# A 12-layer transformer stack in split fp32: gate and up products with the high and low activations side by side

## The chip, the cores and the metric

The kernel runs on one core of a Trainium2 chip. The metric is the device time of one execution in microseconds (us). Before the change it is 2021.1 us, the median of three runs (2020.7 to 2021.57).

## What is computed

Two blocks of two layers each work on 256 tokens of width 1024. Every layer has three sublayers: a feed-forward network, a mixer and a second feed-forward network (FFN), each with an RMS norm ahead of it, one behind it, and a residual sum. There are eight FFNs in all, and the mixers are one retention, one latent attention and two stick-breaking attentions. The change touches the FFN alone:

```python
def swiglu(h, w_gu, w_down):
    g, u = jnp.split(h @ w_gu, 2, axis=-1)
    return (jax.nn.silu(g) * u) @ w_down

x = x + FFN_RES_WEIGHT * rms_norm(swiglu(rms_norm(x, ng[0]), ffn_w_gu[l, 0], ffn_w_down[l, 0]), ng[1])
```

The width of gate and up is 2816. Everything is fp32.

## The kernel before

**Split products.** A weight or an activation in fp32 is split into a high part (rounded to the type fp32r) and a low part (what is left). TensorE multiplies in fp32r, and a product is the sum of three passes: high by high, low by high and high by low. ScalarE makes the high part of a weight slot (`high`, line 890, `w_hi<-raw`), VectorE the low part (`low`, line 1227, `w_lo<-raw,w_hi`). A slot is a piece of weights of 128 x 2048, 1 MB, and a ring of three slots is fed by SyncE's DMAs. A slot is loaded again once its low part is made, and its high part is made again once TensorE has used it (`slot_done`).

**The FFN.** The 2816 columns are cut into 11 chunks of 256. Each chunk has a gate slot, an up slot and a down slot. Below, G, U and D with a number stand for TensorE's work on these slots, with chunk 0 first. G0 and U0 are done by `first_slots` with tokens as rows, and G1 to G10 and U1 to U10 by `gemm_cols` (line 420 and `cols_of`, lines 409 to 411) with the 256 tokens as columns: two column tiles of 128 weights, eight tiles of the inner dimension and three passes, 48 matmuls of 256 columns. D is `gemm_down` (line 488), 24 matmuls of 512 columns into `down[0]` and `down[1]`, which sum over all chunks.

**The order on TensorE in an FFN:** G0 and U0, a small spread of the row scales (line 485), G1, U1, D0, then a loop whose eight passes each do G(i+1), D(i), U(i+1), and then the tail: G10, U10 and `down_tail` (D9 and D10 for the first 128 tokens, then both for the rest). G writes `bank0`, U writes `bank1`.

**Between the products.** For each chunk VectorE scales the gate by the row scales (`gate`, line 1393), ScalarE takes its silu (line 1034), VectorE scales again (`gate_scale`, line 1399) and multiplies by up (`product`, line 1406). ScalarE makes the high part of the result (`act_high`, line 1038) and VectorE the low part (`act_low`, line 1410), which releases D (`act_lo_done`). ScalarE and VectorE run these in a written order, between the splitting of three weight slots per chunk. Each engine takes its own instructions strictly in order, and semaphores join them.

**Behind an FFN** comes `between`: the norm of the result, the update of x, the next norm, its transposes into `bank6` and `bank7`, and the next sublayer's first slots. In the first FFN ScalarE also makes sine and decay tables (`tables`, lines 1018 to 1024) between the loop and the tail.

Of the kernel before, what the change touches and what calls it, by code (L numbers as in the profile page):

```python
# [17 lines left out]
P = 128  # L18
S = 256
# [6 lines left out]
RING = 3  # L26
# [71 lines left out]
def build(nc, ins, out):  # L98
# [3 lines left out]
    with ctx:  # L102
# [10 lines left out]
        h_hi = sb("h_hi", [P, KD, S], f32r)  # L113
        h_lo = sb("h_lo", [P, KD, S], f32r)
# [54 lines left out]
        offsets = af.take(2, 2 * S)  # L169

# [33 lines left out]
        bank0, bank1 = ps("bank0", 512), ps("bank1", 512)  # L204
        down = [ps("down0", 1024), ps("down1", 1024)]
        bank6, bank7 = ps("bank6", 512), ps("bank7", 512)
# [16 lines left out]
        diag_ready, row_mm, row_ready = sem("diag_ready"), sem("row_mm"), sem("row_ready")  # L223
        gate_out, gate_scaled, trig_scaled = sem("gate_out"), sem("gate_scaled"), sem("trig_scaled")
# [170 lines left out]
        def _(pe):  # L395
# [79 lines left out]
            def spread_scale(u):  # L475

                pe.wait_ge(diag_ready, ROWS_BEFORE[u] + 1)
                for t in range(T):
                    last = mm(bank7[:, t * P:(t + 1) * P], cst("ones"), row_diag[:, t, :], start=True, stop=True)
                last.then_inc(row_mm, 1)  # L480
# [141 lines left out]
            for u, kind in enumerate(SUBLAYERS):  # L622
                b = first_slot[u]
                if kind == "ffn":
                    e, g0 = CHUNKS * ffns, (CHUNKS - 1) * ffns
                    first_slots(u + 1, [(b, bank0), (b + 1, bank1)], second=lambda: pe.wait_ge(evac, evacs[0]))
                    spread_scale(u)

                    def chunk(n, i, at=None):

                        pe.wait_ge(gate_out, g0 + i)
                        gemm_cols(n, bank0, at)
                        pe.wait_ge(act_lo_done, e + 1 + i)
                        gemm_down(n + 1, 0, False, at + 1)
                        gemm_cols(n + 2, bank1, at + 2)


                    pe.wait_ge(silu_done, e + 1)
                    gemm_cols(b + 2, bank0)
                    pe.wait_ge(prod_done, e + 1)  # L640
                    for j in range(2):
                        for t in range(T):
                            last = tr(bank6[:, j * S + t * P:j * S + (t + 1) * P], act[:, t * SC + j * P:t * SC + (j + 1) * P], ident)
                    last.then_inc(act_turned, 1)
                    gemm_cols(b + 3, bank1)
                    pe.wait_ge(act_lo_done, e + 1)
                    gemm_down(b + 4, 2, True)
                    with pe.Fori(1, CHUNKS - TAIL) as i:
                        chunk(b + 2, i, at=b + 2 + 3 * i)
                    n = b + 2 + 3 * (CHUNKS - TAIL)  # L650
                    for i in range(CHUNKS - TAIL + 1, CHUNKS):
                        pe.wait_ge(gate_out, g0 + i - 1)
                        gemm_cols(n, bank0)
                        pe.wait_ge(prod_done, e + i)
                        gemm_cols(n + 1, bank1)
# [201 lines left out]
        def _(sc):  # L857
# [47 lines left out]
            def row_copy():  # L905

                rows[0] += 1
                sc.wait_ge(row_mm, rows[0])
                act_fn(row_scale[:, :], bank7[:, 0:S], ACT.Copy).then_inc(row_ready, 1)
# [117 lines left out]
            for u, kind in enumerate(SUBLAYERS):  # L1027
                b = first_slot[u]
                if kind == "ffn":
                    e, g0 = CHUNKS * ffns, (CHUNKS - 1) * ffns  # L1030

                    def silu(i):
                        sc.wait_ge(gate_out, g0 + i)
                        act_fn(silu_g, silu_g, ACT.Silu).then_inc(silu_done, 1)
# [14 lines left out]
                    high(b + 4)  # L1049
                    silu(1)  # L1050
                    sc.wait_ge(act_turned, ffns + 1)
                    act_fn(m_hi[:, 2:4, :], bank6[:, :].rearrange("p (a b) -> p a b", a=2), ACT.Copy).then_inc(act_hi_done, 1)
                    high(b + 5)
                    high(b + 6)
                    act_high(1)
                    high(b + 7)
                    with sc.Fori(1, CHUNKS - TAIL) as i:
                        high(b + 5, b + 5 + 3 * i, (i, b + 5))
                        silu(i + 1)
                        high(b + 6, b + 6 + 3 * i, (i, b + 6))  # L1060
                        act_high(i + 1)
# [4 lines left out]
                    for i in range(1, TAIL):  # L1066
                        high(n + 3)
                        silu(CHUNKS - TAIL + i)
                        act_high(CHUNKS - TAIL + i, 2 * i)
# [149 lines left out]
        def _(ve):  # L1219
# [163 lines left out]
            for u, kind in enumerate(SUBLAYERS):  # L1383
                b = first_slot[u]
                if kind == "ffn":
                    e, g0 = CHUNKS * ffns, (CHUNKS - 1) * ffns

                    def gate(i, n):

                        ve.wait_ge(slot_done, n)  # L1390
                        ve.wait_ge(row_ready, ROWS_BEFORE[u] + 1)
                        ve.wait_ge(prod_done, e + i)
                        v.tensor_tensor(silu_g.rearrange("p (a b) -> p a b", a=2), bank0[:, :].rearrange("p (a b) -> p a b", a=2),  # L1393
                                        row_scale[:, :].unsqueeze(1).broadcast_to([P, 2, S]), ALU.mult).then_inc(gate_out, 1)
# [20 lines left out]
                    for t in range(T):  # L1415
# [5 lines left out]
                    gate(1, b + 3)  # L1421
                    ve.wait_ge(act_hi_done, e + 1)
                    v.tensor_tensor(m_lo[:, 2:4, :], bank6[:, :].rearrange("p (a b) -> p a b", a=2),
                                    m_hi[:, 2:4, :].bitcast(f32), ALU.subtract).then_inc(act_lo_done, 1)
                    low(b + 5)
                    gate_scale(1)
                    product(1, b + 4)
# [5 lines left out]
                    with ve.Fori(1, CHUNKS - TAIL) as i:  # L1433
                        gate(i + 1, b + 3 + 3 * i)
# [3 lines left out]
                        product(i + 1, b + 5 + 3 * i)  # L1438
# [3 lines left out]
                    for i in range(1, TAIL):  # L1442
                        gate(CHUNKS - TAIL + i, n + 1)
                        low(n + 3)
                        gate_scale(CHUNKS - TAIL + i)
                        ve.wait_ge(act_lo_done, e + CHUNKS - TAIL + i)
                        product(CHUNKS - TAIL + i, n + 2)
# [356 lines left out]
```

## Time and profile before

| | |
|---|---|
| median of three runs | 2021.1 us |
| the profiled execution | 2021.38 us |
| its span, first to last instruction | 2019.6 us |
| mean granted clock of TensorE | 0.997 |
| TensorE matmul busy | 1972.3 us, 98% of the span |
| VectorE busy | 1207.8 us, 60% |
| ScalarE busy | 944.2 us, 47% |
| read from HBM | 354 MB, 176 GB/s over the span |

The page gives busy times by engine, then the chain of work that ended last. The time of one matmul in the trace reaches from its issue to its modelled end, and matmuls overlap. What a stream of them costs is read from the distance of their starts.

### The profile page before, as it was taken

How to read it: one execution, taken by the hardware profiler on the slowest of the kernel's cores; microseconds unless marked ns; L12 is line 12 of the kernel's file. 1: busy time of each engine (PE TensorE's matmuls, PEld its weight loads, DVE VectorE, ACT ScalarE, POOL GpSimd, SP SyncE). 2: the span in 40 equal slices, each digit the busy share in tenths (PEclk: the TensorE clock that was granted, in tenths of full speed). 3: DMA queues.
4: the chain of work that ended last, by engine and by line, in shares of the span. 5: the costliest groups of instructions: out<-in, count | busy, mean ns of one | idle time of the engine just before them, and what ended most of it. 6: DMA issues, size and time to landing. Idle time of an engine off the chain costs nothing.

```text
span 2019.6 us, 33423 instructions
## 1 busy us (share of the span) xinstructions
PE 1972.3 (98%) x13768; PEld 1828.3 (91%) x13768; DVE 1207.8 (60%) x1194; ACT 944.2 (47%) x1035; POOL 154.0 (8%) x149
## 2 busy tenths in 40 slices
PE   7999999999999997999999999999999999999998
PEld 6999899999999996899999999889999999989998
DVE  4755656655665566655565556665556556556555
ACT  5444654533443356543353345553345335555333
POOL 3500122000000000000000002100001000300000
PEclk9999999999999999999999999999999999999999
DMA  8655544555465552455565555255555555535553
GB/s 292 208 183 184 175 147 149 195 184 184 162 208 187 187 164 89 156 184 184 185 197 186 185 183 188 89 191 186 183 183 191 185 187 167 188 105 181 184 187 104
DMA packets 262269, 356.35 MB, mean 176 GB/s; under 512 B 9008, under 2 KB 230576, under 8 KB 262192
## 3 DMA queue, kind: packets, MB, share of 16 engines
q1 hardware_dynamic: 258592, 342.15, 51.9%
q0 software_dynamic: 3600, 13.11, 1.8%
q8 instruction: 56, 0.92, 0.2%
q14 instruction: 21, 0.17, 0.0%
HBM read 354.19 MB, written 1.05 MB: 176 GB/s over the span
## 4 chain that ended last, share of the span: by engine, by line
PE 83%; ACT 3%; DVE 1%; issue 1%; POOL 0%; DVEq 0%; POOLq 0%; ACTq 0%
PE down L488 24%; PE bank L409 15%; PE bank L411 15%; PE bank L410 15%; PE bank L447 2%; PE bank L456 2%; PE bank L448 2%; ACT w_hi L890 1%; PE down L766 1%; PE down L767 0%; ACT h_hi L917 0%; ACT junk L929 0%; PE bank L528 0%; PE bank L554 0%; PE down L538 0%
## 5 line engine op out<-in xcount | busy, mean ns | idle before, releaser
L1227 DVE TENSOR_TENSOR w_lo<-raw,w_hi 128x2048 fp32r<-128x2048 f32 x311 | 712.9, 2295 | 411.6 <-ACT w_hi L890 411.2
L890 ACT ACTIVATE w_hi<-raw 128x2048 fp32r<-128x2048 f32 x322 | 615.5, 1912 | 491.1 <-PE down L488 249.9
L409 PE MATMUL bank<-h_hi,w_hi 128*128 128x256 f32 x2944 | 836.3, 284 | 0.0
L411 PE MATMUL bank<-h_hi,w_lo 128*128 128x256 f32 x2944 | 833.1, 283 | 0.0
L410 PE MATMUL bank<-h_lo,w_hi 128*128 128x256 f32 x2944 | 833.0, 283 | 0.0
L409 PEld LDWEIGHTS bank<-h_hi,w_hi 128*128 128x128 f32 x2944 | 564.7, 192 | 6.7 <-issue 2.9
L410 PEld LDWEIGHTS bank<-h_lo,w_hi 128*128 128x128 f32 x2944 | 564.7, 192 | 2.8
L411 PEld LDWEIGHTS bank<-h_hi,w_lo 128*128 128x128 f32 x2944 | 564.7, 192 | 0.0
L488 PE MATMUL down<-w_hi,m_hi 128*128 128x512 f32 x832 | 267.4, 393 | 0.7 <-DVE m_lo L1410 0.7
L488 PE MATMUL down<-w_lo,m_hi 128*128 128x512 f32 x832 | 264.8, 390 | 0.0
L488 PE MATMUL down<-w_hi,m_lo 128*128 128x512 f32 x832 | 264.4, 390 | 0.0
L1038 ACT ACTIVATE m_hi<-big 128x512 fp32r<-128x512 f32 x80 | 50.4, 630 | 322.7 <-DVE big L1406 322.7
L488 PEld LDWEIGHTS down<-w_hi,m_lo 128*128 128x128 f32 x832 | 156.2, 188 | 33.3
L488 PEld LDWEIGHTS down<-w_lo,m_hi 128*128 128x128 f32 x832 | 156.3, 188 | 33.1
L488 PEld LDWEIGHTS down<-w_hi,m_hi 128*128 128x128 f32 x832 | 150.7, 189 | 27.9 <-issue 2.2
L1696 POOL TENSOR_TENSOR stat<-stat,const 128x1 f32<-128x1 f32 x24 | 13.2, 552 | 1496.5 <-ACT stat L872 1496.5
L1406 DVE TENSOR_TENSOR big<-bank,big 128x512 f32<-128x512 f32 x80 | 55.3, 692 | 103.3 <-PE bank L411 103.0
L447 PE MATMUL bank<-w_hi,h_hi 128*128 128x256 f32 x384 | 95.8, 287 | 15.5 <-DVE h_lo L1266 15.4
L448 PE MATMUL bank<-w_hi,h_lo 128*128 128x256 f32 x384 | 94.0, 283 | 0.0
L447 PEld LDWEIGHTS bank<-w_hi,h_hi 128*128 128x128 f32 x384 | 73.3, 191 | 20.5 <-issue 20.2
L1410 DVE TENSOR_TENSOR m_lo<-big,m_hi 128x512 fp32r<-128x512 f32 x80 | 55.3, 692 | 50.2 <-ACT m_hi L1038 50.2
L1393 DVE TENSOR_TENSOR big<-bank,row_scale 128x512 f32<-128x512 f32 x80 | 55.3, 692 | 40.0 <-PE bank L411 39.5
(218 smaller groups left out, 1472.2 us busy)
## 6 DMA issues: line engine op xcount, KB each, us to landing
raw<-in_ffn_w_gu SPq DMA_DIRECT2D x88, 1024.0 KB, 5.1
raw<-in_ffn_w_down SPq DMA_DIRECT2D x88, 1024.0 KB, 5.0
raw<-in_ffn_w_gate SPq DMA_DIRECT2D x44, 1024.0 KB, 5.3
raw<-in_ffn_w_up SPq DMA_DIRECT2D x44, 1024.0 KB, 5.3
raw<-in_w_in SPq DMA_DIRECT2D x20, 1024.0 KB, 5.1
raw<-in_ret_w_in SPq DMA_DIRECT2D x13, 1024.0 KB, 5.3
raw<-in_w_o SPq DMA_DIRECT2D x8, 1024.0 KB, 5.1
raw<-in_w_out SPq DMA_DIRECT2D x8, 1024.0 KB, 4.9
```

Source lines behind the costliest of these rows:

```text
L409: mm(o, w_hi[:, r, c:c + P], hi[:, k, :], start=(k == 0), stop=False)
L410: mm(o, w_hi[:, r, c:c + P], lo[:, k, :], start=False, stop=False)
L411: last = mm(o, w_lo[:, r, c:c + P], hi[:, k, :], start=False, stop=(k == KD - 1))
L447: mm(o, hi[:, k, ts], w_hi[:, n % RING, c:c + SC], start=(k == 0), stop=False)
L448: mm(o, lo[:, k, ts], w_hi[:, n % RING, c:c + SC], start=False, stop=False)
L488: last = mm(down[t][:, c * 512:(c + 1) * 512], a[:, k0 + j, ts], w[:, r, j * D + c * 512:j * D + (c + 1) * 512], start=(first and j == 0 a ...
L890: act_fn(w_hi[:, r, :], raw[:, r, :], ACT.Copy).then_inc(hi_ready, 1)
L1038: act_fn(m_hi[:, k0:k0 + 2, :], act.rearrange("p (a b) -> p a b", a=2), ACT.Copy).then_inc(act_hi_done, 1)
L1227: v.tensor_tensor(w_lo[:, r, :], raw[:, r, :], w_hi[:, r, :].bitcast(f32), ALU.subtract).then_inc(lo_ready, 1)
L1393: v.tensor_tensor(silu_g.rearrange("p (a b) -> p a b", a=2), bank0[:, :].rearrange("p (a b) -> p a b", a=2), row_scale[:, :].unsqueeze(1). ...
L1406: v.tensor_tensor(act, bank1[:, :], silu_g, ALU.mult).then_inc(prod_done, 1)
L1410: v.tensor_tensor(m_lo[:, k0:k0 + 2, :], act.rearrange("p (a b) -> p a b", a=2), m_hi[:, k0:k0 + 2, :].bitcast(f32), ALU.subtract).then_in ...
```

## The change

`gemm_pair` takes the place of `gemm_cols` for G1 to G10 and U1 to U10. The high and low activations `h_hi` and `h_lo` become two halves of one tensor `h_both`, so that for each tile of weights the high part meets both in one matmul of 512 columns (line 436 of the changed kernel), and the low part meets the high activations in one of 256 columns (lines 435 and 438). Each column tile now has a bank of its own, of which columns 0 to 255 hold high by high and low by high-activation products, and columns 256 to 511 the product with the low activations. So a gate or an up result takes two banks: `gate_banks` (formerly bank6 and bank7) and `up_banks` (formerly bank0 and bank1).

The two halves are added outside TensorE. ScalarE copies the side halves to `gate_side` or `up_side` (`side`), and VectorE adds them to the main halves, in `gate` ahead of the scaling by the row scales, and in `product` ahead of the product with the gate. So ScalarE has two operations more per chunk, VectorE two, and there are four new semaphores. The spread row scales go to `down[0]` and chunk 0's transposes to `down[1]`, since bank6 and bank7 are taken. TensorE's wait for `silu_done` ahead of G1 goes. Its wait for the bank of U becomes one for `up_out`, the add in `product`. At the FFN's head `act_low` of chunk 0 now stands ahead of `gate(1)`, and ScalarE's copy for chunk 0 ahead of `silu(1)`.

```diff
-        h_hi = sb("h_hi", [P, KD, S], f32r)
-        h_lo = sb("h_lo", [P, KD, S], f32r)
+        h_both = sb("h_both", [P, KD, 2, S], f32r)
+        h_hi, h_lo = h_both[:, :, 0, :], h_both[:, :, 1, :]
...
+        up_banks = ps("up_banks", 1024)
         down = [ps("down0", 1024), ps("down1", 1024)]
-        bank6, bank7 = ps("bank6", 512), ps("bank7", 512)
+        gate_banks = ps("gate_banks", 1024)
+        gate_parts = gate_banks[:, :].rearrange("p (a b c) -> p a b c", a=2, b=2)
+        up_parts = up_banks[:, :].rearrange("p (a b c) -> p a b c", a=2, b=2)
+        row_bank, turn_bank = down[0][:, 0:S], down[1][:, 0:512]
...
+            def gemm_pair(n, banks, at=None):
+                take(n, at)
+                r = n % RING
+                for j in range(2):
+                    both, one = banks[:, j * 2 * S:(j + 1) * 2 * S], banks[:, j * 2 * S:j * 2 * S + S]
+                    for k in range(KD):
+                        c = k * SC + j * P
+                        h = h_both[:, k, :, :].rearrange("p a b -> p (a b)")
+                        if k == KD - 1:
+                            mm(one, w_lo[:, r, c:c + P], h_hi[:, k, :], start=False, stop=False, skip_group_check=True)
+                        last = mm(both, w_hi[:, r, c:c + P], h, start=(k == 0), stop=(k == KD - 1), skip_group_check=True)
+                        if k < KD - 1:
+                            mm(one, w_lo[:, r, c:c + P], h_hi[:, k, :], start=False, stop=False, skip_group_check=True)
+                last.then_inc(slot_done, 1)
...
                     def chunk(n, i, at=None):
                         pe.wait_ge(gate_out, g0 + i)
-                        gemm_cols(n, bank0, at)
+                        gemm_pair(n, gate_banks, at)
                         pe.wait_ge(act_lo_done, e + 1 + i)
                         gemm_down(n + 1, 0, False, at + 1)
-                        gemm_cols(n + 2, bank1, at + 2)
+                        pe.wait_ge(up_out, g0 + i)
+                        gemm_pair(n + 2, up_banks, at + 2)
-                    pe.wait_ge(silu_done, e + 1)
-                    gemm_cols(b + 2, bank0)
+                    gemm_pair(b + 2, gate_banks)
...
+                    def side(parts, dst, s, n):
+                        sc.wait_ge(slot_done, n)
+                        act_fn(dst, parts[:, :, 1, :], ACT.Copy).then_inc(s, 1)
...
-                    def gate(i, n):
-                        ve.wait_ge(slot_done, n)
+                    def gate(i):
+                        ve.wait_ge(gate_side_out, g0 + i)
+                        ve.wait_ge(prod_done, e + i)
+                        sums = silu_g.rearrange("p (a b) -> p a b", a=2)
+                        v.tensor_tensor(sums, gate_parts[:, :, 0, :], gate_side, ALU.add).then_inc(gate_summed, 1)
+                        ve.wait_ge(gate_summed, g0 + i)
                         ve.wait_ge(row_ready, ROWS_BEFORE[u] + 1)
+                        v.tensor_tensor(sums, sums, row_scale[:, :].unsqueeze(1).broadcast_to([P, 2, S]), ALU.mult).then_inc(gate_out, 1)
...
-                    def product(i, n):
+                    def product(i):
+                        ve.wait_ge(up_side_out, g0 + i)
+                        ve.wait_ge(act_lo_done, e + i)
+                        sums = act.rearrange("p (a b) -> p a b", a=2)
+                        v.tensor_tensor(sums, up_parts[:, :, 0, :], up_side, ALU.add).then_inc(up_out, 1)
+                        ve.wait_ge(up_out, g0 + i)
                         ve.wait_ge(gate_scaled, g0 + i)
-                        ve.wait_ge(slot_done, n)
-                        v.tensor_tensor(act, bank1[:, :], silu_g, ALU.mult).then_inc(prod_done, 1)
+                        v.tensor_tensor(act, act, silu_g, ALU.mult).then_inc(prod_done, 1)
```

TensorE, the start of G in the FFN's loop, before: three passes of 256 columns per weight tile.

```order
L400 ISA [waits gate_out]
L409 MATMUL bank<-h_hi,w_hi 128x256 [waits lo_ready]
L410 MATMUL bank<-h_lo,w_hi 128x256
L411 MATMUL bank<-h_hi,w_lo 128x256
L409 MATMUL bank<-h_hi,w_hi 128x256
L410 MATMUL bank<-h_lo,w_hi 128x256
L411 MATMUL bank<-h_hi,w_lo 128x256
```

The same place with the change:

```order
L407 ISA [waits gate_out]
L436 MATMUL gate_banks<-h_both,w_hi 128x512 [waits lo_ready]
L438 MATMUL gate_banks<-h_both,w_lo 128x256
L436 MATMUL gate_banks<-h_both,w_hi 128x512
L438 MATMUL gate_banks<-h_both,w_lo 128x256
L436 MATMUL gate_banks<-h_both,w_hi 128x512
L438 MATMUL gate_banks<-h_both,w_lo 128x256
```

A wide matmul (512 columns) and a narrow one (256) now alternate, so a G or a U has 16 and 16 where it had 48; in each G and U they stand so but for the last tile of the inner dimension, where the narrow one comes first.

VectorE, the FFN's tail (chunk 10) before. `big` holds the gate, the activation and the side copies; the rows are `gate`, `low` of D10's weights, `gate_scale`, `product`, `act_low` and `low` of the next sublayer's first slot.

```order
L1393 TENSOR_TENSOR big<-bank,row_scale 128x512 [waits prod_done,row_ready,slot_done]
L1227 TENSOR_TENSOR w_lo<-raw,w_hi 128x2048 [waits hi_ready]
L1399 TENSOR_TENSOR big<-big,row_scale 128x512 [waits silu_done]
L1406 TENSOR_TENSOR big<-bank,big 128x512 [waits slot_done,gate_scaled,act_lo_done]
L1410 TENSOR_TENSOR m_lo<-big,m_hi 128x512 [waits act_hi_done]
L1227 TENSOR_TENSOR w_lo<-raw,w_hi 128x2048 [waits hi_ready]
```

The same place with the change:

```order
L1426 TENSOR_TENSOR big<-gate_banks,big 128x512 [waits prod_done,gate_side_out]
L1429 TENSOR_TENSOR big<-big,row_scale 128x512 [waits row_ready,gate_summed]
L1260 TENSOR_TENSOR w_lo<-raw,w_hi 128x2048 [waits hi_ready]
L1434 TENSOR_TENSOR big<-big,row_scale 128x512 [waits silu_done]
L1442 TENSOR_TENSOR big<-up_banks,big 128x512 [waits act_lo_done,up_side_out]
L1445 TENSOR_TENSOR big<-big 128x512 [waits gate_scaled,up_out]
L1449 TENSOR_TENSOR m_lo<-big,m_hi 128x512 [waits act_hi_done]
L1260 TENSOR_TENSOR w_lo<-raw,w_hi 128x2048 [waits hi_ready]
```

`gate` and `product` have each become an add and a product, and the adds wait for ScalarE (`gate_side_out`, `up_side_out`) where the operations before waited for TensorE (`slot_done`).

ScalarE, the first FFN between the loop and the tail's end, before: the decay table's load and exponential, `high` of D10's weights, the silu and its table load, `act_high`, and `high` of the next sublayer's first slot.

```order
L1024 ACT_TABLE_LOAD
L1024 ACTIVATE big<-big 128x3072 [waits expo_ready]
L890 ACTIVATE w_hi<-raw 128x2048 [waits slot_done,raw_in0]
L1034 ACT_TABLE_LOAD
L1034 ACTIVATE big<-big 128x512 [waits gate_out]
L1038 ACTIVATE m_hi<-big 128x512 [waits prod_done]
L890 ACTIVATE w_hi<-raw 128x2048 [waits slot_done,raw_in1]
```

The same place with the change:

```order
L1047 ACT_TABLE_LOAD
L1047 ACTIVATE big<-big 128x3072 [waits expo_ready]
L1057 ACTIVATE big<-gate_banks 128x512 [waits slot_done]
L913 ACTIVATE w_hi<-raw 128x2048 [waits slot_done,raw_in0]
L1061 ACT_TABLE_LOAD
L1061 ACTIVATE big<-big 128x512 [waits gate_out]
L1057 ACTIVATE big<-up_banks 128x512 [waits slot_done]
L1065 ACTIVATE m_hi<-big 128x512 [waits prod_done]
L913 ACTIVATE w_hi<-raw 128x2048 [waits slot_done,raw_in1]
```

The gate's side copy now stands between the decay table and `high`, and up's side copy between the silu and `act_high`.

## Rows read from the trace of the kernel before

**Rows 1.** The page's busy time by engine, and TensorE's granted clock by slice:

```profile
PE 1972.3 (98%) x13768; PEld 1828.3 (91%) x13768; DVE 1207.8 (60%) x1194; ACT 944.2 (47%) x1035; POOL 154.0 (8%) x149
...
PEclk9999999999999999999999999999999999999999
```

**Rows 2.** The page's chain that ended last, by engine:

```profile
PE 83%; ACT 3%; DVE 1%; issue 1%; POOL 0%; DVEq 0%; POOLq 0%; ACTq 0%
```

**Rows 3.** TensorE's waits: line, waited for, us in total, times, longest us:

```profile
PE bank L447 <- DVE h_lo L1266: 15.4, 12, 1.4
...
PE down L488 <- DVE m_lo L1410: 0.7, 1, 0.7
```

**Rows 4.** The chain in order of time: start us, us, what, second FFN:

```profile
498.30 5.47 PE down L488 x24
515.28 5.47 PE down L488 x24
538.02 8.20 PE down L488 x36
546.30 1.92 ACT w_hi L890
```

**Rows 5.** ScalarE's timeline, third FFN's head, a copy out of a bank:

```profile
571.75 0.58 ACT L1052 ACTIVATE m_hi<-bank 128x512 fp32r<-128x512 f32 x1
```

**Rows 6.** Timeline of one loop pass: start us, us, engine, line, operation, [idle before]:

```profile
509.56 0.69 DVE L1406 TENSOR_TENSOR big<-bank,big 128x512 f32<-128x512 f32 x1 [1.51 <-PE bank L411]
...
510.28 0.63 ACT L1038 ACTIVATE m_hi<-big 128x512 fp32r<-128x512 f32 x1 [4.56 <-DVE big L1406]
...
510.82 1.90 ACT L890 ACTIVATE w_hi<-raw 128x2048 fp32r<-128x2048 f32 x1
...
510.95 0.69 DVE L1410 TENSOR_TENSOR m_lo<-big,m_hi 128x512 fp32r<-128x512 f32 x1 [0.70 <-ACT m_hi L1038]
...
512.75 2.29 DVE L1227 TENSOR_TENSOR w_lo<-raw,w_hi 128x2048 fp32r<-128x2048 f32 x1 [1.11 <-ACT w_hi L890]
```

**Rows 7.** The page's DMA issues: count, KB each, median us from issue to landing:

```profile
raw<-in_ffn_w_gu SPq DMA_DIRECT2D x88, 1024.0 KB, 5.1
```

**Rows 8.** Timeline at the tail of the second FFN:

```profile
537.86 0.63 PE L488 MATMUL down<-w_hi,m_hi 128*128 128x512 f32 x2
538.16 0.69 DVE L1406 TENSOR_TENSOR big<-bank,big 128x512 f32<-128x512 f32 x1 [0.96 <-PE bank L411]
...
538.88 0.63 ACT L1038 ACTIVATE m_hi<-big 128x512 fp32r<-128x512 f32 x1 [4.09 <-DVE big L1406]
...
539.55 0.69 DVE L1410 TENSOR_TENSOR m_lo<-big,m_hi 128x512 fp32r<-128x512 f32 x1 [0.70 <-ACT m_hi L1038]
...
540.61 0.39 PE L488 MATMUL down<-w_hi,m_hi 128*128 128x512 f32 x1
```

**Rows 9.** Timeline at the tail of the first FFN, vector, scalar and tensor engine:

```profile
209.94 0.69 DVE L1406 TENSOR_TENSOR big<-bank,big 128x512 f32<-128x512 f32 x1 [1.51 <-PE bank L411]
...
213.01 0.42 ACT L1021 ACTIVATE trig<-big 128x288 f32<-128x288 f32 x1
...
215.08 2.77 ACT L1024 ACTIVATE big<-big 128x3072 f32<-128x3072 f32 x1
...
219.68 2.29 DVE L1227 TENSOR_TENSOR w_lo<-raw,w_hi 128x2048 fp32r<-128x2048 f32 x1 [3.29 <-ACT w_hi L890]
...
220.96 0.63 ACT L1034 ACTIVATE big<-big 128x512 f32<-128x512 f32 x1
...
222.67 0.69 DVE L1406 TENSOR_TENSOR big<-bank,big 128x512 f32<-128x512 f32 x1
...
223.55 0.61 PE L488 MATMUL down<-w_hi,m_lo 128*128 128x512 f32 x2
...
224.90 0.47 PE L488 MATMUL down<-w_hi,m_hi 128*128 128x512 f32 x1 [0.73 <-DVE m_lo L1410]
...
225.21 0.39 PE L488 MATMUL down<-w_lo,m_hi 128*128 128x512 f32 x1
```

More of the change, by code:

```diff
@@ L169, in build @@
         offsets = af.take(2, 2 * S)
+        gate_side, up_side = af.take(2, S), af.take(2, S)
         am = Area()
@@ L223, in build @@
         diag_ready, row_mm, row_ready = sem("diag_ready"), sem("row_mm"), sem("row_ready")
+        gate_side_out, gate_summed, up_side_out, up_out = (sem(n) for n in ("gate_side_out", "gate_summed", "up_side_out", "up_out"))
         gate_out, gate_scaled, trig_scaled = sem("gate_out"), sem("gate_scaled"), sem("trig_scaled")
@@ L478, in spread_scale @@
                 for t in range(T):
-                    last = mm(bank7[:, t * P:(t + 1) * P], cst("ones"), row_diag[:, t, :], start=True, stop=True)
+                    last = mm(row_bank[:, t * P:(t + 1) * P], cst("ones"), row_diag[:, t, :], start=True, stop=True)
                 last.then_inc(row_mm, 1)
@@ L642, in _ @@
                         for t in range(T):
-                            last = tr(bank6[:, j * S + t * P:j * S + (t + 1) * P], act[:, t * SC + j * P:t * SC + (j + 1) * P], ident)
+                            last = tr(turn_bank[:, j * S + t * P:j * S + (t + 1) * P], act[:, t * SC + j * P:t * SC + (j + 1) * P], ident)
                     last.then_inc(act_turned, 1)
-                    gemm_cols(b + 3, bank1)
+                    gemm_pair(b + 3, up_banks)
                     pe.wait_ge(act_lo_done, e + 1)
@@ L652, in _ @@
                         pe.wait_ge(gate_out, g0 + i - 1)
-                        gemm_cols(n, bank0)
-                        pe.wait_ge(prod_done, e + i)
-                        gemm_cols(n + 1, bank1)
+                        gemm_pair(n, gate_banks)
+                        pe.wait_ge(up_out, g0 + i - 1)
+                        gemm_pair(n + 1, up_banks)
                         n += 2
@@ L908, in row_copy @@
                 sc.wait_ge(row_mm, rows[0])
-                act_fn(row_scale[:, :], bank7[:, 0:S], ACT.Copy).then_inc(row_ready, 1)
+                act_fn(row_scale[:, :], row_bank, ACT.Copy).then_inc(row_ready, 1)
             rows = [0]
@@ L1049, in _ @@
                     high(b + 4)
+                    side(gate_parts, gate_side, gate_side_out, b + 3)
+                    sc.wait_ge(act_turned, ffns + 1)
+                    act_fn(m_hi[:, 2:4, :], turn_bank.rearrange("p (a b) -> p a b", a=2), ACT.Copy).then_inc(act_hi_done, 1)
                     silu(1)
-                    sc.wait_ge(act_turned, ffns + 1)
-                    act_fn(m_hi[:, 2:4, :], bank6[:, :].rearrange("p (a b) -> p a b", a=2), ACT.Copy).then_inc(act_hi_done, 1)
                     high(b + 5)
+                    side(up_parts, up_side, up_side_out, b + 4)
                     high(b + 6)
@@ L1057, in _ @@
                     with sc.Fori(1, CHUNKS - TAIL) as i:
+                        side(gate_parts, gate_side, gate_side_out, b + 3 + 3 * i)
                         high(b + 5, b + 5 + 3 * i, (i, b + 5))
@@ L1060, in _ @@
                         high(b + 6, b + 6 + 3 * i, (i, b + 6))
+                        side(up_parts, up_side, up_side_out, b + 5 + 3 * i)
                         act_high(i + 1)
@@ L1066, in _ @@
                     for i in range(1, TAIL):
+                        side(gate_parts, gate_side, gate_side_out, n + 1)
                         high(n + 3)
                         silu(CHUNKS - TAIL + i)
+                        side(up_parts, up_side, up_side_out, n + 2)
                         act_high(CHUNKS - TAIL + i, 2 * i)
@@ L1420, in _ @@
                     low(b + 4)
-                    gate(1, b + 3)
                     ve.wait_ge(act_hi_done, e + 1)
-                    v.tensor_tensor(m_lo[:, 2:4, :], bank6[:, :].rearrange("p (a b) -> p a b", a=2),
+                    v.tensor_tensor(m_lo[:, 2:4, :], turn_bank.rearrange("p (a b) -> p a b", a=2),
                                     m_hi[:, 2:4, :].bitcast(f32), ALU.subtract).then_inc(act_lo_done, 1)
+                    gate(1)
                     low(b + 5)
                     gate_scale(1)
-                    product(1, b + 4)
+                    product(1)
                     low(b + 6)
@@ L1433, in _ @@
                     with ve.Fori(1, CHUNKS - TAIL) as i:
-                        gate(i + 1, b + 3 + 3 * i)
+                        gate(i + 1)
                         low(b + 5, b + 5 + 3 * i)
@@ L1437, in _ @@
                         low(b + 6, b + 6 + 3 * i)
-                        product(i + 1, b + 5 + 3 * i)
+                        product(i + 1)
                         act_low(i + 1)
@@ L1442, in _ @@
                     for i in range(1, TAIL):
-                        gate(CHUNKS - TAIL + i, n + 1)
+                        gate(CHUNKS - TAIL + i)
                         low(n + 3)
                         gate_scale(CHUNKS - TAIL + i)
-                        ve.wait_ge(act_lo_done, e + CHUNKS - TAIL + i)
-                        product(CHUNKS - TAIL + i, n + 2)
+                        product(CHUNKS - TAIL + i)
                         act_low(CHUNKS - TAIL + i, 2 * i)
```

6 lines of the change are left out of this document (2 added, 4 removed).

## The prediction, made before the changed kernel ran

> **What bounds the kernel now.** I read the busy times first: matmuls fill 98% of the span, VectorE 60%, ScalarE 47%, and TensorE's granted clock is in the top tenth in every slice [rows 1]. It is 0.997 of the upper of the two levels (2.4 GHz) over the run, so no clock is to be won. Then the chain that ended last: TensorE holds 83% of it, ScalarE 3%, VectorE 1% [rows 2]. Then TensorE's waits: the only repeated one is at the borders between sublayers (15.4 us in 12 waits), and in all FFNs it waits once for an activation's low part, 0.7 us [rows 3]. So the FFN loop is bound by what TensorE is given, and a pass is worth what its matmuls cost.
>
> A pass takes 16.98 us, the distance of two D's in the chain [rows 4]. D has 24 matmuls of 512 columns in 5.47 us, 227.9 ns each. The other 11.51 us are G and U, 96 matmuls of 256 columns, 119.9 ns each. Two widths give two unknowns: 256 columns more cost 108.0 ns (0.422 ns a column), and a matmul costs 119.9 - 108.0 = 11.9 ns whatever its width. The change adds no column and takes none away: 768 per weight tile before and after. What it takes away is one matmul in three, that is, one fixed part.
>
> **The gain on TensorE.** A weight tile costs 3 x 119.9 = 359.7 ns now and 227.9 + 119.9 = 347.8 ns after, if a mixed stream costs what its widths cost in streams of their own. A G or U has 16 tiles, an FFN has 20 such G and U (10 each), there are 8 FFNs: 2560 tiles x 11.9 ns = 30.4 us. A G falls from 5.76 to 5.57 us and a pass to 16.60. No row shows the two widths in alternation, so I bound it: at worst the pair costs three equal passes (saving 0), at best it costs its 768 columns alone, 320 ns at 2.4 GHz (saving 39.7). I take 11.9, since both widths show the same fixed part beside much weight loading.
>
> The Trainium skill, "TensorE: Matmul & The Clock Gate", section on the back-to-back issue gap, gives a warm gap of N/2.4 + 2.5 ns, a fixed part of 2.5 ns. The rows disagree: 11.9. By 2.5 the gain would be 2560 x 2.5 = 6.4 us in place of 30.4.
>
> **What is added in the loop.** ScalarE gets two copies out of banks per chunk, at 0.58 us, the price of such a copy of 128x512 [rows 5]. VectorE gets two operations of 128x512 at 0.69 [rows 6]. Its load per pass becomes 3 x 2.29 + 6 x 0.69 = 11.0 us of 16.60. I count from the end of a U. Today the product starts at once (509.56) and `act_low` ends at 511.64, 2.1 us later [rows 6], while TensorE first wants it at the next D (515.28, [rows 4]), 5.7 us after U's end. With the change, copy, add and two hand-overs of 0.04 come ahead: 0.04 + 0.58 + 0.04 + 0.69 + 0.03 = 1.4 us, so `act_low` ends at 3.5, under a G of 5.57. Cover left: 2.1 us.
>
> Queued behind this on VectorE is the `low` of the slot that U freed; its ScalarE half starts right behind `act_high` [rows 6] and is 1.4 us later too. It ends at 6.9 and is wanted by the next U at 11.0. Behind it `gate`, now add and scaling, ends at 8.3; its bank is wanted by the next G at 16.6. The next `low` ends at 10.7 (wanted at 16.6), the one of D's slot at 15.3 (wanted at 22.2). The new wait for `up_out` ahead of U is met at 1.4, U starts at 11.0. SyncE's loads wait for `low`: the latest shift makes a load start at 6.9, it lands 5.1 us later [rows 7] at 12.0, and its `high` is not due before 19. So the loop pays nothing, and if the cover of 2.1 us were gone, each further microsecond would cost 1 us per pass. The head of the FFN is the same: `act_low` of chunk 0 has a U of 5.57 us over it, and dropping the wait for `silu_done` gains nothing, since no G or U is among TensorE's waits today; a matmul of theirs is line 409, and the list between the two rows shown has none [rows 3].
>
> **What is added at the tail.** Here the cover is short. Behind U10 stands only D9's first half, 12 matmuls: from 537.86 to 540.61, 2.75 us [rows 8]. U10's last result lies 0.16 behind D9's first issue, at 538.02. Today the product starts at 538.16, and `act_low` ends at 540.24, just ahead of D10 at 540.61. The first FFN shows what follows a late one: product at 222.67, D10 at 224.90, which is 2.23 us, and the first step of the stream is 0.31 in place of 0.23 (225.21) [rows 9]. With the change, the product starts 1.40 behind 538.02, D10 can start 1.40 + 2.23 = 3.63 behind it, and it would have started 2.59 behind it. So it is late by 1.04, with the slow first step 1.12 us. What follows hangs on it: ScalarE's `high` at 546.30 comes right behind the D's [rows 4], so the delay passes on whole. VectorE's `low` of the next slot is 1.3 us later, and the x update behind it also waits for D10's result, so it shifts about 1.1. In seven FFNs: 7 x 1.12 = 7.8 us.
>
> The first FFN is worse. The decay and sine tables sit on ScalarE ahead of the tail: they start 3.1 us after the product of chunk 9 (209.94 to 213.01) and end at 217.85, and the silu of chunk 10 only comes at 220.96 [rows 9]. Today D10 is late there by 224.90 - 224.00 = 0.9 us, since D9's last pair starts at 223.55 and takes 0.45. With the change, the chain ahead of the tables is longer by 1.36 (chunk 9's copy and add), the gate's copy adds 0.6 ahead of `high`, the `low` (219.68) and the rescaling behind it move with it, and the product has its add ahead (0.72): 2.68 later against U9's end. TensorE gets there 2 x 0.19 = 0.38 earlier. D10 is late by 0.9 + 3.06 = 4.0, so 3.1 us are added.
>
> **The sum:** -30.4 + 7.8 + 3.1 = -19.5 us. On the profiled execution (2021.38 us, with a span of 2019.6) that is 2001.9; it lies 0.3 above the median, so against 2021.1 it is 2001.6 us. I bound the terms, leaving the far ends of the pair's price to the rivals: a pair that saves 10 to 13 ns (25.6 to 33.3), some 1.5 ns about the rows' value, a tail of 0.8 to 1.6 us (5.6 to 11.2), the first FFN 2.5 to 4.5. That gives 1995.9 to 2011.2.
>
> **The rivals.**
>
> - *The mixed stream saves nothing (slower).* Place: each switch between widths in G and U. A wide matmul streams for 213 ns, a narrow one for 107, and the weights for the wide one must load under the narrow one. If the exchange costs what the saved pass cost, G and U keep their 5.76 us, and the tails remain: 2021.1 + 10.9 = 2032.0. It decides for slower from a saving under 10.9 / 2560 = 4.3 ns. Against it: at the switches between D and U today I see no extra step, and 256-column streams already load every tile under 107 ns. 9%. By the 2.5 ns of the skill's rule named above, the time would be 2021.1 - 6.4 + 10.9 = 2025.6, and it belongs to this case.
> - *The tails cost nothing.* The borders already hold waits of up to 1.4 us [rows 3]; if the late D10 only ate into these, the gain alone would stay: 2021.1 - 30.4 = 1990.7. Against it: the chain through `high` at 546.30 starts from D's own end [rows 4]. 8%.
> - *A new wait in the loop.* If copy and add held `act_low` up by 0.5 us beyond the cover in the 64 passes, 32 us come on: 2033.6. That needs 2.6 us more than the rows give. 3%.
> - *A mixed stream cheaper than its parts,* towards 320 ns a tile: 2021.1 - 2560 x 0.0397 + 10.9 = 1930.4 at the very best. Nothing in the rows points there. 2%.
> - *The change doesn't do what it says:* the rows of the order show 16 and 16 matmuls in place of 48 in each G and U. 1%.
>
> **How the numbers follow.** The forecast has 77%: 2001.6. The range reaches from the free tails (1990.5) to the forecast's upper bound (2011.0): about 85%, less the forecast's own fringe. A measurement here can tell about 0.2% (4 us) from no change. Faster by more: forecast, free tails and the cheap stream, 0.87 less a fringe, 0.86. Same: a saving near 4.3 ns, 0.04. Slower: 0.10.
>
> **What would show it.** In the profile after: passes of 16.60 us; wide and narrow starts 228 and 120 ns apart; a wait of D on `act_low` in all eight tails, about 0.9 us idle in seven and near 4 in the first; no wait on `up_out` or `gate_out`; TensorE's matmul count down by 2560. Wrong would be a tile of more than 355 ns, or waits for `act_low` within the loop.

## The result and the profile after

The changed kernel takes 2011.16 us (median of five runs, 2010.75 to 2012.5) beside 2021.1 us for the kernel before in the same runs. The ratio is 0.9955, with an interval of 0.9943 to 0.9966, so it is 9.9 us faster, where 19.5 were forecast. The profiled execution took 2010.94 us with a span of 2009.1, against 2019.6 before: 10.5 less.

The page: busy times, TensorE's granted clock, and the chain that ended last.

```profile
PE 1952.7 (97%) x11208; PEld 1690.2 (84%) x11208; DVE 1304.2 (65%) x1354; ACT 1039.0 (52%) x1195; POOL 155.9 (8%) x149
...
PEclk9999999999999999999999999999999999999999
...
PE 91%; ACT 5%; DVE 2%; issue 1%; DMA 0%; POOL 0%; DVEq 0%; SPq 0%; POOLq 0%; ACTq 0%
```

Against [rows 1] and [rows 2]: 2560 matmuls fewer, VectorE 96 us and ScalarE 95 us busier, and TensorE bounds the kernel as before. TensorE's waits, where [rows 3] had 0.7 us for D:

```profile
PE up_banks L470 <- DVE h_both L1299: 14.9, 11, 1.4
...
PE down L511 <- DVE m_lo L1449: 9.7, 8, 3.4
```

D now waits for the low activation in eight places, 9.7 us in all. No matmul of G1 to G10 or U1 to U10 (lines 435 to 438) is in the list, so neither `up_out` nor `gate_out` holds the loop up. The chain in order of time, answering to [rows 4]:

```profile
225.14 7.31 PE down L511 x24
...
498.20 5.45 PE down L511 x24
514.92 5.45 PE down L511 x24
540.90 5.71 PE down L511 x24
...
576.80 5.45 PE down L511 x24
...
730.90 5.71 PE down L511 x24
...
857.92 5.45 PE down L511 x24
```

A pass is 514.92 - 498.20 = 16.72 us, where 16.60 was forecast and 16.98 stood before. D takes 5.45 of it, which leaves 11.27 us for 32 tiles: **352.2 ns a tile**, not 347.8. TensorE's timeline shows where the other 4.4 ns sit:

```profile
375.97 0.40 PE L436 MATMUL gate_banks<-h_both,w_hi 128*128 128x512 f32 x1
376.21 0.28 PE L438 MATMUL gate_banks<-h_both,w_lo 128*128 128x256 f32 x1
376.32 0.40 PE L436 MATMUL gate_banks<-h_both,w_hi 128*128 128x512 f32 x1
376.55 0.28 PE L438 MATMUL gate_banks<-h_both,w_lo 128*128 128x256 f32 x1
376.67 0.40 PE L436 MATMUL gate_banks<-h_both,w_hi 128*128 128x512 f32 x1
```

From a wide start to the narrow one behind it are 0.24 and 0.23 us, from a narrow start to the next wide one 0.11 and 0.12: over a longer stretch about 235 and 117 ns, where streams of one width take 227 and 120.

The tail of the second FFN, beside [rows 8], with the chain of helpers ahead of D10:

```profile
537.11 0.62 PE L511 MATMUL down<-w_hi,m_hi 128*128 128x512 f32 x2
...
537.32 0.60 ACT L1057 ACTIVATE big<-up_banks 128x512 f32<-128x512 f32 x1 [2.44 <-PE up_banks L436]
...
537.95 0.69 DVE L1442 TENSOR_TENSOR big<-up_banks,big 128x512 f32<-128x512 f32 x1 [0.94 <-ACT big L1057]
...
538.67 0.69 DVE L1445 TENSOR_TENSOR big<-big 128x512 f32<-128x512 f32 x1
...
540.06 0.69 DVE L1449 TENSOR_TENSOR m_lo<-big,m_hi 128x512 fp32r<-128x512 f32 x1 [0.70 <-ACT m_hi L1065]
...
540.90 0.47 PE L511 MATMUL down<-w_hi,m_hi 128*128 128x512 f32 x1 [0.90 <-DVE m_lo L1449]
```

Copy, add, product, high and low part follow one another as forecast, and TensorE stands for 0.90 us. In a loop pass the same five operations begin at 492.60 and end at 496.03, 2.17 us ahead of the D at 498.20: the cover forecast at 2.1 us is there.

The tail of the first FFN, beside [rows 9]:

```profile
221.15 0.61 PE L511 MATMUL down<-w_hi,m_lo 128*128 128x512 f32 x2
225.14 0.47 PE L511 MATMUL down<-w_hi,m_hi 128*128 128x512 f32 x1 [3.37 <-DVE m_lo L1449]
225.45 0.39 PE L511 MATMUL down<-w_lo,m_hi 128*128 128x512 f32 x1
...
226.61 0.63 PE L511 MATMUL down<-w_hi,m_lo 128*128 128x512 f32 x1
227.03 0.63 PE L511 MATMUL down<-w_hi,m_hi 128*128 128x512 f32 x1
```

The wait of 3.37 us is followed by something that no row of before had in this place: from 226.18 on the starts lie 0.43 us apart, twice 0.227 less a little. The view by stretches gives busy times by engine and, ahead of the last two numbers (the DMA share and GB/s), the granted clock:

```profile
222.00:225.00 3.00, 0.00 (x0) 0.00 (x0) 2.27 (x4) 1.36 (x2) 0.00 (x0) 1.00 0.63 203
226.00:229.00 3.00, 3.00 (x9) 2.37 (x8) 2.89 (x2) 0.97 (x4) 0.00 (x0) 0.51 0.09 25
230.00:233.00 3.00, 3.00 (x15) 2.48 (x14) 2.23 (x4) 1.20 (x4) 0.57 (x1) 1.00 0.97 322
```

TensorE was idle up to 225.14 and then worked for about 1 us at full clock; from 226 to 229 its clock is at the lower level (1.2 GHz), and by 230, with TensorE busy all the while, it is back at 2.4. D10 takes 7.31 us there, against 5.74 before.

A last difference lies where the change does nothing, in the mixer behind the third FFN. The same stretch before, and then after:

```profile
782.00:790.00 8.00, 8.00 (x31) 6.68 (x31) 4.76 (x16) 3.73 (x13) 0.00 (x0) 0.66 0.26 85
```

```profile
782.00:790.00 8.00, 7.43 (x37) 5.61 (x36) 5.54 (x19) 5.40 (x20) 0.00 (x0) 1.00 0.10 36
```

Here it was the kernel before that ran at a lower clock. From the end of the third FFN's D10 to the next FFN's first D it needs 861.39 - 737.67 = 123.72 us (737.67 is the end of 8.20 us that begin at 729.47), the changed one 857.92 - 736.61 = 121.31. G1 and U1 explain 0.24 of that; some 2.2 us are the mixer's. In the profiles of all ten kernels in this document the stretch is shortest where the clock is 1.00 throughout it, in the changed kernel and in the run with wide ones first (121.2); where it falls, the stretch takes 1.3 to 3.8 us more, G1 and U1 apart. The changed kernel is thus a favoured one to compare with.

### The profile page after: what moved, and what is told of

Read it like the earlier page. It is cut to its first block, busy times and chain, and to the rows that moved or that the text cites. A ratio compares the mean times of both kernels' runs of the same rounds, so it can differ in the third digit from the quotient of the medians.

```text
span 2009.1 us, 28783 instructions
## 1 busy us (share of the span) xinstructions
PE 1952.7 (97%) x11208; PEld 1690.2 (84%) x11208; DVE 1304.2 (65%) x1354; ACT 1039.0 (52%) x1195; POOL 155.9 (8%) x149
## 4 chain that ended last, share of the span: by engine, by line
PE 91%; ACT 5%; DVE 2%; issue 1%; DMA 0%; POOL 0%; DVEq 0%; SPq 0%; POOLq 0%; ACTq 0%
PE down L511 26%; PE gate_banks L436 15%; PE up_banks L436 15%; PE up_banks L438 7%; PE gate_banks L438 7%; PE up_banks L470 3%; PE up_banks L479 3%; PE up_banks L471 3%; PE up_banks L416 2%; PE up_banks L417 2%; PE up_banks L418 2%; ACT w_hi L913 1%; PE up_banks L435 1%; PE gate_banks L435 1%; PE gate_banks L551 1%
## 5 line engine op out<-in xcount | busy, mean ns | idle before, releaser
L436 PE MATMUL gate_banks<-h_both,w_hi 128*128 128x512 f32 x1280 | 453.1, 398 | 0.0
L436 PE MATMUL up_banks<-h_both,w_hi 128*128 128x512 f32 x1280 | 452.7, 398 | 0.0
L438 PE MATMUL up_banks<-h_both,w_lo 128*128 128x256 f32 x1120 | 314.3, 281 | 0.0
L438 PE MATMUL gate_banks<-h_both,w_lo 128*128 128x256 f32 x1120 | 314.3, 281 | 0.0
L436 PEld LDWEIGHTS up_banks<-h_both,w_hi 128*128 128x128 f32 x1280 | 235.3, 188 | 45.9
L436 PEld LDWEIGHTS gate_banks<-h_both,w_hi 128*128 128x128 f32 x1280 | 235.3, 188 | 44.0
L438 PEld LDWEIGHTS gate_banks<-h_both,w_lo 128*128 128x128 f32 x1120 | 211.6, 189 | 6.7
L438 PEld LDWEIGHTS up_banks<-h_both,w_lo 128*128 128x128 f32 x1120 | 211.5, 189 | 6.2
L1442 DVE TENSOR_TENSOR big<-up_banks,big 128x512 f32<-128x512 f32 x80 | 55.2, 690 | 134.4 <-ACT big L1057 134.4
L416 PE MATMUL up_banks<-h_both,w_hi 128*128 128x256 f32 x384 | 111.0, 289 | 0.0
```

The source lines that it names most:

```text
L416: mm(o, w_hi[:, r, c:c + P], hi[:, k, :], start=(k == 0), stop=False)
L436: last = mm(both, w_hi[:, r, c:c + P], h, start=(k == 0), stop=(k == KD - 1), skip_group_check=True)
L438: mm(one, w_lo[:, r, c:c + P], h_hi[:, k, :], start=False, stop=False, skip_group_check=True)
L1442: v.tensor_tensor(sums, up_parts[:, :, 0, :], up_side, ALU.add).then_inc(up_out, 1)
```

## The experiments

Three readings of the 352 ns a tile were to be told apart. **Mix:** a matmul of 512 columns costs 227 ns behind others of its width and about 235 behind narrow ones, so the order decides. **Bank:** adding to columns that the matmul right ahead has just written is slow. **Helpers:** the new copies and adds on ScalarE and VectorE slow TensorE down. Then the terms of the tails were put to the test. In the diffs, wide(j, k) and narrow(j, k) stand for the matmul of 512 and of 256 columns for column tile j and inner tile k, and ... for what is left out. "Before" took 2020.7 to 2021.0 us beside these runs.

**All wide.** The narrow matmuls are made 512 columns wide too, which adds a product of the low parts. One run.

```diff
-    mm(one, w_lo[:, r, c:c + P], h_hi[:, k, :], ...)
+    mm(both, w_lo[:, r, c:c + P], h, ...)
```

> Each narrow matmul of a G or U is made wide too (the low weights also meet the low activations, a term the other kernels leave out), so a G is 32 matmuls of 512 columns, all in one bank per column tile and all on fresh weights. Theory 'mix' (a wide matmul costs about 235 ns only where narrow ones ran just before, 227 in a stream of its own): 227 ns per matmul, G 7.26 us, a pass 5.45 + 2 x 7.26 = 19.97 us. Theory 'bank' (a matmul that adds to the bank of the one before it is slower; D's take two banks in turn): 235 ns, G 7.52, a pass 20.5 us. Theory 'helpers' (the added copies and adds of ScalarE and VectorE slow TensorE): 235 ns as well.

It took 2268.79 us. From its chain:

```profile
431.17 5.44 PE down L516 x24
451.12 5.44 PE down L516 x24
```

A pass is 19.95 us, so 14.51 / 64 = 226.7 ns a matmul. Weights still alternate between high and low and each matmul adds to the bank of the one ahead, and copies and adds run as before: none of these costs anything with one width. Mix foretold this, and neither bank nor helpers did.

**Wide ones first.** Of each G and U first the 16 wide matmuls, then the 16 narrow ones.

```diff
-    for j in range(2):
-        for k in range(KD): wide(j, k); narrow(j, k)
+    for j in range(2):
+        for k in range(KD): wide(j, k)
+    for j in range(2):
+        for k in range(KD): narrow(j, k)
```

> Same matmuls, another order: in each G and U the 16 wide ones first, then the 16 narrow ones, so the widths change twice per G and not 32 times. 'Mix': only the first few wide ones of each G pay some 8 ns, a tile of one wide and one narrow falls from 352 to about 349.5 ns, 2560 x 2.7 = 7 us less: 2004 us. 'Bank': banks stay as they were, a wide one 235 and a narrow one 120, 355 ns, 2018 us. 'Helpers': no change, 2011 us.

2001.65 us (1999.44 to 2004.36), ratio 0.9907 with an interval of 0.989 to 0.9923. TensorE's timeline over a U, a G and the first matmul of D:

```profile
485.79 3.79 PE L435 MATMUL up_banks<-h_both,w_hi 128*128 128x512 f32 x16
489.42 2.08 PE L438 MATMUL up_banks<-h_both,w_lo 128*128 128x256 f32 x16
491.33 3.82 PE L435 MATMUL gate_banks<-h_both,w_hi 128*128 128x512 f32 x16
494.98 2.08 PE L438 MATMUL gate_banks<-h_both,w_lo 128*128 128x256 f32 x16
496.89 0.40 PE L518 MATMUL down<-w_hi,m_hi 128*128 128x512 f32 x1
```

The sixteen wide ones of U stand behind a D, which is wide: 3.63 / 16 = 226.9 ns each. Those of G stand behind narrow ones: 3.65 / 16 = 228.1. Narrow ones take 119.4. A pass is 16.57 us and a tile (16.57 - 5.47) / 32 = 346.9 ns, 5.3 less than in the changed kernel, with the same matmuls. From the second FFN's first D to the third's are 575.18 - 386.61 = 188.57 us, where the changed kernel has 576.80 - 386.80 = 190.00: 1.43 less, 11.4 in eight FFNs, by the order alone. The time fell by 9.5 and the span by 10.1, since the first FFN's D10, again behind a wait and at the lower clock, took 8.51 us in place of 7.31.

**Blocks of four.** Four wide, four narrow, and so on. One run.

```diff
+    for k0 in range(0, KD, 4):
+        for k in range(k0, k0 + 4): wide(j, k)
+        for k in range(k0, k0 + 4): narrow(j, k)
```

> The change's matmuls in blocks: four wide, four narrow, four wide, four narrow per column tile, so a quarter of the switches. 'Per switch' (the one wide matmul right behind a narrow one is late): a tile of one wide and one narrow costs about 348.6 ns, a pass 5.47 + 32 x 0.3486 = 16.62 us. 'Lasting' (after narrow ones the next five or so wide ones cost about 233, as at the start of D in the kernel before): nearly all four of a block pay, 351.5 ns, a pass 16.72 us, no better than strict alternation.

2009.09 us, a pass of 16.69 and D of 5.49, so 350.0 ns a tile. It lies between the two expectations and settles neither. Above the 346.9 of the run before, this is 12 ns for each block of four pairs; in alternation it is 5.3 for each pair. So one change of width costs more than an alternation shows, and it lasts for several wide matmuls.

**The other bank.** Widths alternate as in the change, but each narrow matmul adds to the bank of the other column tile than the wide one ahead of it.

```diff
+    wide(1, 0)
+    for k in range(KD): wide(0, k); narrow(1, k)
+    for k in range(1, KD): wide(1, k); narrow(0, k)
+    narrow(0, 0)
```

> The changed kernel with wide and narrow matmuls still in alternation, but each narrow one adds to the bank of the other column tile than the wide one ahead of it (wide tile 0 with narrow tile 1, then the reverse). Same matmuls, same columns. If the extra time comes from mixing the widths, starts stay near 236 and 117 ns, a tile at 351 to 352 ns, a pass at 16.6 to 16.7 us, and the time at 2007 to 2011 us. If it came from a narrow matmul adding to columns that the matmul right ahead of it has just written, starts would be 227 and 120, a tile 347, a pass 16.57 and the time about 2000.

2014.24 us (2013.61 to 2016.8), ratio 0.9971 with an interval of 0.996 to 0.9982. From its chain:

```profile
480.46 5.46 PE down L520 x24
497.21 5.46 PE down L520 x24
```

16.75 us a pass, (16.75 - 5.46) / 32 = 352.8 ns a tile, a little above the 351 to 352 of mix and far from the 347 of bank: bank falls, and mix alone is left. The time is 3 us above the range given. In the profile the 121.31 us of the changed kernel, from the end of the third FFN's D10 to the next first D, are 861.02 - 735.95 = 125.07 here, 3.8 more, and the granted clock in that mixer falls again:

```profile
782.00:790.00 8.00, 8.00 (x32) 6.75 (x31) 4.95 (x16) 3.92 (x14) 0.00 (x0) 0.67 0.25 87
```

On the other side D10 of the first FFN took 5.70 us here, 1.6 less, at full clock, behind a wait of 3.3. 3.8 - 1.6 and some 2 us of longer passes are about the 4.2 us by which the span is longer than the changed kernel's.

**Sides left out.** No copies and no adds: the product of the high weights with the low activations is computed but not added, so the output lacks it.

```diff
-    side(gate_parts, gate_side, gate_side_out, ...)
-    side(up_parts, up_side, up_side_out, ...)
-    v.tensor_tensor(sums, up_parts[:, :, 0, :], up_side, ALU.add)
-    v.tensor_tensor(act, act, silu_g, ALU.mult)
+    v.tensor_tensor(act, up_parts[:, :, 0, :], silu_g, ALU.mult)
```

(The gate likewise; both wait for TensorE as before the change.)

> The wide and narrow matmuls as in the change, but the side halves are left out of the result: no copies on ScalarE, no adds on VectorE, and gate and product wait for TensorE as before. 'Helpers': TensorE's tile falls from 352 to 348 ns (11 us) and the waits at the tails (9.7 us now, 0.7 before) go: 1991 us. 'Mix' and 'bank': the tile stays at 352 ns and only the tails' waits go: 2011.2 - 9 = 2002 us. If the tails' waits were hidden by the borders behind them: 2011.

2001.0 us (1999.05 to 2001.87), ratio 0.9901 with an interval of 0.9884 to 0.9917. Its wait for the low activation, and its chain:

```profile
PE down L511 <- DVE m_lo L1438: 1.0, 1, 1.0
...
222.62 5.72 PE down L511 x24
...
393.77 5.45 PE down L511 x24
410.49 5.45 PE down L511 x24
```

Passes stay at 16.72 us, so helpers are out: they do not slow TensorE in the loop by a single step. What goes is the tails' part: D waits for a low activation once, 1.0 us in the first FFN (0.7 before the change), and D10 there takes 5.72 us. The helpers cost 10.2 us in the total, and none of it lies in the passes: from D at 510.81 to the next FFN's first at 571.53 are 60.72 us where the changed kernel has 61.88, 8.1 less in seven tails, and the second FFN begins 4.1 earlier (first D at 382.69 beside 386.80). The mixer behind the third FFN, where the clock falls again, gives 1.6 back, and 8.1 + 4.1 - 1.6 is the 10.6 by which the spans differ.

**Three passes at the tail.** U10 alone is computed as before the change (three narrow passes), so that its product needs neither copy nor add.

```diff
-    gemm_pair(n + 1, up_banks)
+    gemm_three(n + 1, up_banks)
```

> One part undone: U10 alone is made with three narrow passes again, so the product at the tail needs no copy and no add. U10 costs 0.12 us more in 8 FFNs (1.0 us). If D10's wait passes on whole: seven tails lose 0.9 us of idle and 0.08 of a slow first step, the first FFN about 1.4 of its 3.4: 2011.2 + 1.0 - 6.9 - 1.4 = 2003.9 us, and D10 waits in the first FFN alone. If the borders swallow the wait: 2012 us.

2006.07 us (2004.41 to 2007.43), ratio 0.9925 with an interval of 0.9909 to 0.9942. Its waits, and its chain at the second FFN:

```profile
PE down L524 <- DVE m_lo L1461: 2.7, 1, 2.7
```

```profile
225.14 8.59 PE down L524 x24
...
516.21 5.45 PE down L524 x24
538.68 8.20 PE down L524 x36
577.07 5.45 PE down L524 x24
```

Seven of the eight waits are gone, and D9 and D10 are one piece again. From one D (516.21) to the next FFN's first (577.07) are 60.86 us, where the changed kernel has 576.80 - 514.92 = 61.88: 1.02 us per FFN, 7.1 in seven, where 6.9 less 0.8 for the slower U10 was expected.

The total fell by 5.1 us and the span by 4.5, where 7.3 were expected. In the first FFN the wait is 0.7 shorter, but D10 took 8.59 us in place of 7.31, longer at the lower clock: 0.6 more together. TensorE also came to that wait 0.7 later (D9's last pair at 221.82 beside 221.15), of which U10 explains 0.1. And from the end of the third FFN's D10 to the next first D, a stretch with no edit in it, it needed 858.54 - 735.86 = 122.68 us in place of 121.31, 1.4 more, with the clock down again. 7.1 - 0.6 - 0.7 - 1.4 is 4.4, near the span's 4.5.

**Both:** wide ones first, and three passes at the tail. The diffs are those above.

> Wide ones first in each G and U, and U10 in three narrow passes without copy and add. If the two effects add (e2 took 9.5 us off the change, e5 5.1): 2011.2 - 9.5 - 5.1 = 1996.6 us, with D10 waiting in the first FFN alone, some 2.8 us. If they share a cause, nearer 2001.

1993.63 us (1991.85 to 1995.63), ratio 0.9867 with an interval of 0.9851 to 0.9882. It is 17.5 us below the changed kernel, where 9.5 and 5.1 add up to 14.6. In the tails the gains do add up: from D at 511.69 to the next FFN's first at 572.28 are 60.59 us, 1.29 below the changed kernel, beside 0.33 for wide ones first (61.55) and 1.02 for three passes. Most of the other 3 us is the first FFN's D10, 7.34 us here, which had cost the two runs 1.2 and 1.3 us more. One wait is left, and behind it the slow D10:

```profile
PE down L531 <- DVE m_lo L1468: 2.8, 1, 2.8
```

```profile
223.13 7.34 PE down L531 x24
```

**Tables early:** the same, and in the first FFN ScalarE's tables move from ahead of the tail into its loop, behind the fourth pass.

```diff
-    with sc.Fori(1, CHUNKS - TAIL) as i: one_pass(i)
-    tables()
+    with sc.Fori(1, 5) as i: one_pass(i)
+    tables()
+    one_pass(5)
+    with sc.Fori(6, CHUNKS - TAIL) as i: one_pass(i)
```

> As e7_both, with ScalarE's sine and decay tables of the first FFN moved from the end of its loop to its middle, where ScalarE is idle for half of a pass. If the last wait of D10 is the tables' (2.7 us of idle left in e5): it goes, no new wait comes in the loop, and e7_both less 2.8 us: 1993.8. If the wait has another cause, or the tables now hold up a pass: as e7_both or slower.

1988.89 us (1988.75 to 1989.42), ratio 0.9843 with an interval of 0.983 to 0.9857. The first FFN's second half of D9 and D10 are one piece:

```profile
217.88 8.20 PE down L531 x36
```

It gave 4.7 us where 2.8 were expected. The span fell by 4.4 (1991.9 to 1987.5): 2.8 of wait, and 1.6 that D10 had lost at the lower clock (7.34, against 5.7 at full clock). This is the fastest version found, 31.8 us below the kernel before beside it and 22.3 below the change.

## Why the prediction was wrong, by its own steps

**The saving per tile is the step that failed.** It was put as "a weight tile costs 3 x 119.9 = 359.7 ns now and 227.9 + 119.9 = 347.8 ns after, if a mixed stream costs what its widths cost in streams of their own", and the sum took 11.9 ns. Measured: 359.7 - 352.2 = 7.5 ns, 19.2 us in 2560 tiles in place of 30.4. The condition in the sentence did not hold, and the bound of "some 1.5 ns" about 11.9 was far too narrow where no row showed alternation. The fixed part itself was about right: wide ones first make 346.9 ns a tile, 0.9 less than forecast. So 11.2 us of gain were lost, and the order of the matmuls is what lost them.

**"At the switches between D and U today I see no extra step"** was a misreading, and it carried the weight against the slower rival. The trace of before shows the step, just small. At the start of a D behind a narrow U, in pairs of wide matmuls:

```profile
538.33 0.62 PE L488 MATMUL down<-w_lo,m_hi 128*128 128x512 f32 x2
538.79 0.62 PE L488 MATMUL down<-w_hi,m_lo 128*128 128x512 f32 x2
539.25 0.62 PE L488 MATMUL down<-w_hi,m_hi 128*128 128x512 f32 x2
539.70 0.61 PE L488 MATMUL down<-w_lo,m_hi 128*128 128x512 f32 x2
540.15 0.62 PE L488 MATMUL down<-w_hi,m_lo 128*128 128x512 f32 x2
```

From 537.86 [rows 8] the pairs lie 0.47, 0.46, 0.46, 0.45 and 0.45 us apart: the first two wide ones behind narrow ones cost about 235 ns each, the next four about 230, the later ones 227. The 227.9 of the prediction is the mean of a D with these steps in it. By one D per pass that is 0.02 us (5.47 before, 5.45 now that G ends on a wide matmul); in alternation every wide matmul pays.

**The rival "the mixed stream saves nothing"** had the right place, the switch between widths, at a smaller price: 7.5 ns are left, above the 4.3 from which it would have turned the sign. Its reason, that the weights of a wide matmul must load under a narrow one, does not account for the rows above: the second and third pairs of a D stand behind wide ones and are slow as well, 0.46 us against 0.45. The Trainium skill, "TensorE: Matmul & The Clock Gate", section "Wait — 56ns, not 53.3ns?", gives 2.5 ns as a matmul's fixed cost at full clock. The trace disagrees for these fp32r matmuls: two equal streams put it at 11.9 [rows 4], and taking one matmul in three away saved 7.5 even with the mixing in the price.

**The seven tails** were right in sum, by two misses that cancel. Idle time is 0.90 us (forecast: late by 1.04), and D10 behind it takes 5.71 where 12 matmuls fewer of the piece before leave 8.20 - 2.73 = 5.47, 0.24 more (forecast: 0.08). From D at 514.92 to the next FFN's first D the changed kernel takes 61.88 us, before 576.65 - 515.28 = 61.37. Five G and U in between save 5 x 0.12 = 0.6, so a tail costs 1.1 us, as forecast: 7.8 in seven. With that the rival "the tails cost nothing" falls.

**The first FFN** came to 4.2 us, not 3.1. D10 was forecast 3.1 later and waits 2.6 longer (3.37 us against 0.73, which the prediction read as 0.9). The missing part is the clock: 7.31 - 5.74 = 1.6 us at the lower level, which the prediction did not have. Removing the wait, with the tables early, removed both.

**The loop** was right: no wait on `up_out`, `gate_out` or `act_low`, a cover of 2.2 us, and the run without copies and adds has the same pass. The rivals of a new wait in the loop and of a cheaper mixed stream fell.

**The sum now,** on the two profiles: -19.2 (tiles), -1.4 (about 70 D, 0.02 each), +7.8 (tails), +4.2 (first FFN) and -2.2 (the mixer that ran slow before) is -10.8. The spans differ by 10.5, and 0.3 stay open. So 2.2 us of the measured gain are not of the change's making, as far as these two profiles go. Without them the time would be some 2013 us, beyond the slow end of the stated range (2011.2): that 2011.16 lies inside it is luck.

Two small slips carry no weight: by the prediction's own sums 1990.5 and 2011.0 are 1990.7 and 2011.2, and the waits at the borders are not the only repeated ones, as the mixers have some too (L546, 2.1 us in four).

## What to carry to other kernels

The price of a matmul read from streams of one width did not hold where widths alternate: put the wide ones in a row, then the narrow ones, if the sum allows it. Look for such a price at every border between two kinds of work in the trace at hand, and bound it by what the first few steps behind a border show, not by the stream's mean. Work moved to other engines may be free in a loop and still stand bare at its tail, where a cheaper form for the last step alone can pay.

## What was not expected of the hardware

A wide matmul costs more behind narrow ones: about 235 ns against 227 in alternation, with 117 against 120 for the narrow one, and in a longer stream it takes some five or six wide ones to settle. The bank, the change between high and low weights and the helpers are ruled out by the runs; why it is so stays open.

Half clock behind a wait: in the first FFN TensorE stood for 2.7 to 3.5 us in six of the kernels. In five D10 then took 7.3 to 8.6 us, part of it at the lower clock, and in one (the other bank, 3.3 us of idle) it stayed at full clock with 5.70. Behind waits of 0.7 to 1.0 us, in three kernels, D10 took 5.72 to 5.74. So the fall goes with the longer waits but does not always come. The Trainium skill, "TensorE: Matmul & The Clock Gate", section "What's actually happening", says that the throttled state is the default and that activity lifts it; the trace agrees in that the clock came back while TensorE was busy (0.51 from 226 to 229, 1.00 from 230). The same fall comes and goes in a mixer that no edit touched, worth 2.2 us between before and after and 3.8 between after and the other bank, so a difference of 2 to 4 us between two of these kernels need not come from the edit itself.
